# Who evicts the second half of each sample's value sums: VectorE's addition or ScalarE's copy

## What was changed

VectorE's addition is taken out. ScalarE copies the second chunk's value sum too, unscaled, into a new buffer `pvs_odd` (a part of `rstd`), at the end of its next turn; after the last turn it does so for the last chunk. `sample_sums` multiplies both buffers by `head_of` and adds the products in the bank. VectorE waits for `pexp_ready` before it reads `corr`.

```diff
--- before.py
+++ after.py
@@ -360,6 +360,7 @@
         turned3, _ = place(after_mq1, TSLOTS - 1, GP * QHP)
         turned = [turned3[:, k, :] for k in range(TSLOTS - 1)] + [turned_last]
         fourfold, _ = place(0, 4, 4 * QB)
+        pvs_odd = rstd[:, 0:2 * KV].rearrange("p (s c) -> p s c", s=2)
         wkT, q = place(q, H, 2 * P)
         wq8, q = place(after_pages, (CB + RB) * NB * H)
         zrow, q = place(q, ZCOLS)
@@ -1340,7 +1341,9 @@
                 pe.matmul(b[:, 0:H], ones[0:TWO, :], psums[0:TWO, :], start=True, stop=True).then_inc(full(("ptot", n)), 1)
                 b = claim(pe, ("pvT", n))
                 for ct in range(2):
-                    mm = pe.matmul(b[:, ct * H:(ct + 1) * H], pvs2[n % 2][:, ct * P:(ct + 1) * P], head_of, start=True, stop=True)
+                    at = slice(ct * P, (ct + 1) * P)
+                    pe.matmul(b[:, ct * H:(ct + 1) * H], pvs2[n % 2][:, at], head_of, start=True, stop=False)
+                    mm = pe.matmul(b[:, ct * H:(ct + 1) * H], pvs_odd[:, n % 2, at], head_of, start=False, stop=True)
                 mm.then_inc(full(("pvT", n)), 1)
 
             lanes[0] = 4
@@ -2067,10 +2070,6 @@
                     b = filled(dve, ("sc", v))
                     dve.tensor_reduce(pmax[0:TWO, v % 2:v % 2 + 1], b[0:TWO, 0:GC], X, ALU.max).then_inc(pmax_ready, 1)
                 done = (c - 3) // 2
-                if c >= 3 and c % 2:
-                    filled(dve, ("pv", c - 2))
-                    freed(dve, ("pv", c - 3))
-                    dve.tensor_tensor(pvs2[done % 2], pvs2[done % 2], bank_of(("pv", c - 2))[:, 0:KV], ALU.add).then_inc(free(("pv", c - 2)), 1)
                 if 2 * c + 2 < GROUPS:
                     turn_rope(2 * c + 2)
                 if 1 <= c <= CHUNKS:
@@ -2085,6 +2084,7 @@
                     dve.wait_ge(mx_ready, v + 1)
                 if c >= 3 and c % 2:
                     rs = rsum[0:TWO, done % 2 * 2:done % 2 * 2 + 2]
+                    dve.wait_ge(pexp_ready, done + 1)
                     link(dve.scalar_tensor_tensor(out=rtot[0:TWO], in0=rs[:, 0:1], scalar=corr[0:TWO, done % 2:done % 2 + 1], in1=rs[:, 1:2],
                                                   op0=ALU.mult, op1=ALU.add))
                     if done:
@@ -2654,6 +2654,9 @@
                     if n >= 2:
                         filled(act, ("pvT", n - 2))
                     copy(("pv", c - 1), pvs2[n % 2], scale=corr[:, n % 2:n % 2 + 1])
+                elif c:
+                    copy(("pv", c - 1), pvs_odd[:, (n - 1) % 2])
+            copy(("pv", CHUNKS - 1), pvs_odd[:, (NB - 1) % 2])
             for kt in range(KT):
                 freed(act, (("o", 1, kt), 0))
                 freed(act, (("o", 1, kt), 1))
```

## What the kernel has to compute

```python
def mla_sample_attend(q_lat, q_pe, ckv_past, kpe_past, ckv_new, kpe_new):
    s_past = einsum('bqhc,bkc->bhqk', q_lat, ckv_past) + einsum('bqhr,bkr->bhqk', q_pe, kpe_past)
    s_new = einsum('bqhc,bkc->bhqk', q_lat, ckv_new) + einsum('bqhr,bkr->bhqk', q_pe, kpe_new)
    p = softmax(concatenate([s_past, s_new], -1) * MLA_SCALE, -1)
    return einsum('bhqk,bkc->bqhc', p[..., :P], ckv_past) + einsum('bhqk,bkc->bqhc', p[..., P:], ckv_new)
```

## Baseline

| | before |
|---|---|
| time, median of 3 runs | 2202.15 us (2198.89 to 2206.69) |
| profiled execution: its span | 2203.0 us |
| the same execution, busy | TensorE 1995.9, VectorE 1141.7, ScalarE 780.4, GpSimd 536.6 us |
| stretch 1350 to 1365 us, busy of 15 | TensorE 12.18, VectorE 13.15, ScalarE 4.81, GpSimd 6.93 us |
| the same stretch | granted TensorE clock 1.00, DMA share 0.74 |
| stretch 1410 to 1415 us, after the paged chunks | granted TensorE clock 0.54 |

### Its profile

One profiled execution on the slowest core, in us unless ns is written; L12 is line 12 of the kernel. 1 busy time (PEld: TensorE's weight loads), 2 busy tenths in 40 slices (PEclk: granted clock), 3 DMA queues, 4 the chain that ended last, 5 costly groups with the idle time before them and its releaser, 6 DMA issues.

```text
span 2203.0 us, 35103 instructions
## 1 busy us (share of the span) xinstructions
PE 1995.9 (91%) x13348; PEld 1763.4 (80%) x13348; DVE 1141.7 (52%) x1857; ACT 780.4 (35%) x1440; POOL 536.6 (24%) x601
## 2 busy tenths in 40 slices
PE   7999988899999999999898688794999999999993
PEld 6888778877899999998644544584999999999992
DVE  4356374572333233242344388413766766776674
ACT  2344452331222122120134023204555555555552
POOL 0100101010033023200300134002644553463362
PEclk9999988887999999999898599897999999999996
DMA  8422200061233424042700457405967977886783
GB/s 209 129 58 58 60 1 4 1 185 31 66 87 82 120 67 130 14 122 66 278 20 20 153 209 298 154 1 177 301 201 216 302 219 214 250 267 194 231 232 129
DMA packets 323791, 305.96 MB, mean 139 GB/s; under 512 B 20557, under 2 KB 306656, under 8 KB 319552
## 3 DMA queue, kind: packets, MB, share of 16 engines
q1 hardware_dynamic: 305044, 225.73, 35.0%
q0 software_dynamic: 18640, 78.72, 10.4%
HBM read 276.42 MB, written 28.14 MB: 138 GB/s over the span
## 4 chain that ended last, share of the span: by engine, by line
PE 62%; issue 22%; DVE 7%; POOL 4%; ACT 3%; DMA 3%; SPq 0%; POOLq 0%; ACTq 0%; DVEq 0%
PE bank L1471 15%; PE bank L582 15%; PE bank L1467 7%; PE bank L1466 2%; POOL actL L2823 2%; PE bank L1375 1%; PE bank L875 1%; ACT memv L2650 1%; PE bank L887 1%; POOL actH L2820 1%; PE bank L1358 1%; PE bank L1077 1%; PE bank L1079 1%; PE bank L1081 1%; PE bank L1262 1%
## 5 line engine op out<-in xcount | busy, mean ns | idle before, releaser
L1471 PE MATMUL bank<-eh,ex_high 128*128 128x352 f32 x1232 | 353.2, 357 | 0.0
L582 PE MATMUL bank<-hT,w_ring 128*128 128x260 f32 x1440 | 327.7, 389 | 1.4 <-DVE hT L2130 0.8
L1467 PE MATMUL bank<-eh,gu_pair_low 128*128 128x176 f32 x1408 | 319.9, 248 | 0.0
L582 PEld LDWEIGHTS bank<-hT,w_ring 128*128 128x128 f32 x1440 | 277.1, 193 | 47.5 <-issue 3.4
L1467 PEld LDWEIGHTS bank<-eh,gu_pair_low 128*128 128x128 f32 x1408 | 265.4, 192 | 0.0
L2229 DVE TENSOR_TENSOR gu_pair_low<-gu_pair,ex_high 128x1024 fp32r<-128x1024 f32 x176 | 216.4, 1234 | 48.1 <-ACT ex_high L2701 48.1
L1471 PEld LDWEIGHTS bank<-eh,ex_high 128*128 128x128 f32 x1232 | 233.6, 190 | 0.0
L2701 ACT ACTIVATE ex_high<-gu_pair 128x1024 fp32r<-128x1024 f32 x176 | 179.4, 1049 | 33.1 <-DMA gu_pair<-in_we_up 27.7
L2295 ACT ACTIVATE arena<-bank 128x512 f32<-128x512 f32 (+4 forms) x176 | 76.7, 455 | 309.8 <-PE bank L582 124.6
L1471 PE MATMUL bank<-eact,ex_high 128*128 128x352 f32 x640 | 180.3, 355 | 0.0
L1467 PE MATMUL bank<-eact,down_pair_low 128*128 128x176 f32 x704 | 162.7, 246 | 0.0
(11 more groups left out here) (510 smaller groups left out, 3663.8 us busy)
## 6 DMA issues: line engine op xcount, KB each, us to landing
down_pair<-in_we_down SPq DMA_DIRECT2D x32, 1408.0 KB, 12.9
gu_pair<-in_we_gate SPq DMA_DIRECT2D x40, 1024.0 KB, 9.1
gu_pair<-in_we_up SPq DMA_DIRECT2D x40, 1024.0 KB, 7.9
w_ring<-in_w_in_a SPq DMA_DIRECT2D x26, 512.0 KB, 4.0
w_ring<-in_w_gate SPq DMA_DIRECT2D x22, 512.0 KB, 3.8
w_ring<-in_w_up SPq DMA_DIRECT2D x22, 512.0 KB, 3.9
arena<-in_w_down SPq DMA_DIRECT2D x16, 704.0 KB, 5.5
slots<-arena POOLq DMA_DIRECT2D x4, 2560.0 KB, 19.1
```

Source lines behind the costliest of these rows:

```text
L582: mm = pe.matmul(out[i][:, 0:hi - lo], w_ring[:, s, kt, :], rhs[:, kt, lo:hi], start=(kt == 0), stop=(kt == KT - 1))
L1467: mm = pe.matmul(out[:, 0:SLOTS], low, x[:, 0, :], start=False, stop=False)
L1471: mm = pe.matmul(out[:, 0:2 * SLOTS], top, x.rearrange("p a b -> p (a b)"), start=False, stop=last)
```

## A guess before measuring

The path through value sums, scores, maxima, exponentials and ScalarE's eight spreading copies was taken to bound the stage; 2202 us plus about 19 us for seven delayed samples, the eighth about even, gave 2221 us, range 2212 to 2230.

## Measured

New time over old: 1.0154, so slower.

The kernel with the change takes 2237.98 us (median of 4 runs, 2234.09 to 2243.14) against 2202.45 us before (4 runs, 2198.89 to 2206.69). The ratio is 1.0154 with a 95% interval of 1.0125 to 1.0183: slower by about 34 us, and more than the prediction's range allows.

A forecast was written before the change was run, and what follows sets the result against it.

The forecast's parts named there:

- The addition was off the path, so taking it out gains almost nothing: VectorE's addition, 0.42 us per sample: TensorE's transpose of the maxima releases the maximum that counts, so almost nothing is gained.
- The copy costs ScalarE 0.47 us and the four products about 0.54 us: Added work: ScalarE's second copy, about 0.47 us like the first, and four more products in `sample_sums`, about 0.54 us.
- The sums and the last score blocks move behind the spreading copies, 2.7 us a sample, 19 us in all: TensorE's next value sums start at about 1372.2 instead of 1369.46: 2.7 us for each of seven samples, about 19 us.
- The traces give no sign that the granted clock would fall, and so the sum held no term for it: TensorE's granted clock, 1.00 in the stage, was expected to hold; no time was added for a fall.
- The longer idle gap: TensorE's longer wait could lower its granted clock; named as a possibility, with no size in us and no separate chance.
- the 0.54: TensorE's granted clock behind the stage, cited beside 1.00 in the stage when naming the possible fall.

## Looking back

### Why the prediction was right in direction and too small in size

The prediction put the kernel at 2221 us; it took 2237.98 us. The main cause is the place of the second copy in ScalarE's program. It stands behind the eight copies that spread the following chunk's probabilities, so the bank of the second value sum comes free only then; TensorE, whose sums of the sample wait for that bank, sits idle for 3.3 us in six of the eight samples and for 2.55 us in a seventh, and runs at half its clock behind each of these seven gaps. Both parts, the work that is pushed behind the gap and the lower clock, cost about as much: 18.2 and 20.9 us of the stage. With the copy moved to the head of the turn and all else of the change kept, the kernel took 1.001 of the time before (0.9989 to 1.0032), instead of 1.0154.

- *The addition was off the path, so taking it out gains almost nothing:* right. VectorE now idles for 1.40 us where it added, and the reduction of the maxima starts 0.25 us after TensorE's transpose begins, as before. With the early copy the sample period is 17.89 us, as with the addition.
- *The copy costs ScalarE 0.47 us and the four products about 0.54 us:* the unscaled copy takes 0.38 us, the products 0.44 us at full clock. Neither costs anything measurable by itself: with the copy early, the same products run while TensorE would wait for the spreading copies anyway, and that wait shrinks from 1.03 to 0.58 us.
- *The sums and the last score blocks move behind the spreading copies, 2.7 us a sample, 19 us in all:* right, and well sized. With products without a use in the gap, which keep the clock up, a period grew by 2.58 us and the stage by 18.2 us; the kernel took 1.0092 of the time before.
- *The traces give no sign that the granted clock would fall, and so the sum held no term for it:* this is the step that failed. The longer idle gap was named as a risk and priced at nothing. In fact the clock fell to 0.53 behind the gap in the middle samples, and the sums, the remaining score blocks and the whole value sums, 3.91 us of work at full clock, took 7.17 us. That is 3.3 us a sample; over the stage of the two profiled executions, 162.0 us with the change and 141.1 us with the filled gap, it is 20.9 us. By the ratios of the whole kernel the clock's part is smaller, (1.0154 - 1.0092) x 2202 = 14 us; their intervals (1.0125 to 1.0183 and 1.0059 to 1.0124) only just keep apart, so that its size in the whole time is known less well than in the stage. The profiled execution of the change was the longest of its four (2243.14 us) and that with the filled gap the shortest of its five (2220.57 us), so the 20.9 us may be too much; which of the two parts is the larger stays open.
- *The trace of the kernel before did have a sign of it.* Right behind the paged chunks, after TensorE had been busy for only 2.15 of 5 us, the granted clock was 0.54 in the next 5 us. There the 32 instructions of the last value sums follow an idle gap of 3.65 us, and they take 3.64 us instead of 1.93:

```profile
1411.37 3.64 PE L1375 MATMUL bank<-arena,memv 128*32 128x256 f32 x32 [3.65 <-ACT memv L2650]
```

The prediction named the 0.54 and did not ask what stood ahead of it. Its own numbers gave a gap nearly as long: sums that had started at 1366.52 us, without a pause behind the score blocks, were to start at 1369.93. That row alone would not have proved that the somewhat shorter gap lets the clock fall too.

With nothing but a wait for the spreading copies put before the sums, in the kernel that still had VectorE's addition and neither the second copy nor the added products, the stage grew by 29.0 us and the kernel took 1.0127 of the time before (2230.57 us). The sums (0.86 us) and the score blocks (0.85 us) that it pushes back make 1.71 us a sample, 12 us in all, and the remaining 17 us fit the fallen clock: a mean of 0.89 over 151.9 us leaves 0.11 x 151.9 = 17 us of full clock ungranted (an estimate). This split was worked out and not measured apart.

The Trainium skill, in the section "HAM oscillation — how this bites in real kernels" of the page "TensorE: Matmul & The Clock Gate", describes a loop in which the wait of every turn lets the clock fall, so that each turn starts at the low rate again. The trace agrees: the stage's clock is 0.86 in the mean where the kernel with the filled gap has 1.00. The wait is for a transfer there and for ScalarE's copy here.

### What to carry to other kernels

When an eviction moves to another engine, look at what stands ahead of it in that engine's program and who waits for the bank: here 0.38 us of copying behind eight other copies cost 34 us, and the same copy placed where its engine was idle cost nothing that could be measured (a ratio of 1.001, 0.9989 to 1.0032). The wait that was added to TensorE had two prices here, the work that is pushed behind it and the lower clock of up to 7 us behind it; where a trace shows the clock at the lower level behind one idle stretch, price the second from those rows. Whether a suspected cost is the clock can be asked directly, by filling the gap with products that nobody reads.

### What the runs showed of the hardware that was not expected

Behind an idle gap of 3.32 us TensorE worked almost without a pause (7.19 of 7.30 us, 1371.5 to 1378.8 us) at a mean clock of 0.53 before the full one came back, so one short gap in a sample was enough to bring the stage to 0.86. Shorter gaps were followed by the lower clock too: 2.55 us in the seventh sample of the change (0.65 over 1442.1 to 1446.9 us), 3.07 and 2.30 us in the kernel with the wait alone (0.58 over 1427 to 1431 us behind the latter). The gaps of up to 1.78 us that the kernel before has in its stage were not: its clock there is 1.00. Filling 2.86 us of the gap, with 0.49 us of idle time left, kept it at 1.00.

A long gap isn't needed for a fall, though. The kernel with the early copy has one dip, in a place where TensorE had only paused for 0.58 us. Its windows ahead of the dip and in it (busy us of TensorE, its weight loads, VectorE, ScalarE, GpSimd, with the number of instructions; then the granted TensorE clock, the DMA share, GB/s):

```profile
1346.00:1348.90 2.90, 2.36 (x20) 1.64 (x18) 2.90 (x5) 2.04 (x8) 0.48 (x2) 1.00 0.99 404
1348.90:1352.40 3.50, 3.46 (x34) 1.76 (x36) 2.55 (x9) 0.00 (x0) 1.47 (x3) 0.56 0.32 129
```

TensorE was busy for 2.36 of 2.90 us at clock 1.00, and then the clock was 0.56 for 3.5 us; that period took 19.58 us instead of 17.89. The other samples of the same execution have the same pauses and no dip, and why this one fell stays open. The Trainium skill says in the section "A second HAM failure mode: psum-queue depth-cycling" of "TensorE: Matmul & The Clock Gate" that frequent short pauses between groups of products can make the clock go back and forth; whether the dip is of that kind, one dip in one execution does not show.
